# A wider pitch for the rows of the weight array: 4352 bytes in place of 4096

## The edit

The floats per row in the array become 1024 + 64 = 1088, so rows lie 4352 bytes apart. The three buffers in SBUF no longer take their size from `HU` and keep 1024 floats. `weight_stream` is not edited, and makes the wider array because it takes `HU`; the 64 floats at the end of each row hold zeros and are never read. The array in device memory grows from 298 to 316 MB a core.

```diff
@@ -46,7 +46,7 @@
 NB = 512
 PK = 2
-HU = PK * NB
+HU = PK * NB + 64
@@ -301,9 +301,9 @@
     raw_at = spot[0]
-    RW = [sb(f"RW{i}", [P, HU]) for i in range(RAW)]
-    WL = [sb(f"WL{i}", [P, HU], F32R, at=raw_at + 4 * HU * i) for i in range(RAW)]
-    WH = [sb(f"WH{i}", [P, HU], F32R) for i in range(HIS)]
+    RW = [sb(f"RW{i}", [P, PK * NB]) for i in range(RAW)]
+    WL = [sb(f"WL{i}", [P, PK * NB], F32R, at=raw_at + 4 * PK * NB * i) for i in range(RAW)]
+    WH = [sb(f"WH{i}", [P, PK * NB], F32R) for i in range(HIS)]
```

## The computation

```python
mod = jnp.dot(jax.nn.silu(c), w_ada[l]) + b_ada[l]       # 2048 x 12288
h = rmsnorm(x, g_mix[l]) * (1 + sc1) + sh1
z = jnp.dot(h, w_in[l])                                  # 2048 x 3856
...                                                      # three mixers give mix
x = x + g1 * jnp.dot(mix, w_out[l])                      # 2048 x 2048
h2 = rmsnorm(x, g_ffn[l]) * (1 + sc2) + sh2
gate, up = jnp.split(jnp.dot(h2, w_gu[l]), 2, axis=-1)   # 2048 x 11264
x = x + g2 * jnp.dot(jax.nn.silu(gate) * up, w_down[l])  # 5632 x 2048
```

## Where the time went without the edit

| | us |
|---|---|
| median of three runs | 995.64 (995.54 to 995.97) |
| profiled execution | 997.57 |
| its span, slowest core (core 7) | 995.7 |
| spans of the 8 cores | 982.0 to 995.7 |
| PE busy on core 7 | 860.1 (86%) |
| DVE busy | 643.7 (65%) |
| ACT busy | 486.3 (49%) |
| moved by DMA | 302.96 MB, mean 304 GB/s |

### One profiled run, no edit

How to read it: one execution, slowest core, us unless ns; L and a number is a source line. 1 busy time by engine, 2 the same in 40 slices (tenths; PEclk the granted TensorE clock), 3 DMA queues, 4 the chain that set the end, 5 groups by cost and what they waited for, 6 DMA issues and landing times.

```text
span 995.7 us, 11543 instructions; the slowest of 8 cores (982.0 to 995.7 us)
## 1 busy us (share of the span) xinstructions
PE 860.1 (86%) x4343; PEld 502.0 (50%) x4343; DVE 643.7 (65%) x754; ACT 486.3 (49%) x593; POOL 49.6 (5%) x55
## 2 busy tenths in 40 slices
PE   0677778999999888998879899999989999989986
PEld 0133446878776633535346455545544555545543
DVE  5334434676777246344378688878777888877875
ACT  2112123412131166335266477767666677676764
POOL 4000000000000030100014000000000000000000
PEclk9868889999999988998989899999999999999998
DMA  8999999999999896897899999999999999999994
GB/s 285 325 332 330 333 289 304 283 314 310 292 329 282 275 283 221 245 277 232 250 300 345 297 333 334 337 328 328 331 334 329 339 327 340 328 320 312 341 332 145
DMA packets 86450, 302.96 MB, mean 304 GB/s; under 512 B 9922, under 2 KB 12255, under 8 KB 86190
## 3 DMA queue, kind: packets, MB, share of 16 engines
q1 hardware_dynamic: 84650, 297.41, 92.7%
q0 software_dynamic: 1456, 4.57, 1.8%
q10 hardware_dynamic: 288, 0.23, 0.1%
HBM read 300.31 MB, written 1.93 MB: 304 GB/s over the span
## 4 chain that ended last, share of the span: by engine, by line
PE 49%; DMA 33%; DVE 9%; ACT 4%; issue 3%; SPq 1%; ACTq 0%; DVEq 0%
DMA RW<-in_weights 33%; PE PB L1337 13%; PE PB L1338 12%; PE PB L1339 12%; PE PB L1262 4%; ACT WH L618 3%; DVE WL L891 3%; DVE AD L912 2%; PE PB L1300 1%; SPq L519 1%; DVE WX L891 1%; PE PB L1534 1%; PE PB L1387 1%; DVE X L1110 1%; PE PB L1395 1%
## 5 line engine op out<-in xcount | busy, mean ns | idle before, releaser
L618 ACT ACTIVATE WH<-RW 128x1024 fp32r<-128x1024 f32 (+2 forms) x376 | 385.4, 1032 | 304.7 <-DMA RW<-in_weights 294.6
L891 DVE TENSOR_TENSOR WL<-RW,WH 128x1024 fp32r<-128x1024 f32 (+1 forms) x338 | 411.5, 1229 | 155.6 <-ACT WH L618 151.7
L1337 PE MATMUL PB<-WH,H2H 128*68 128x512 f32 x352 | 142.9, 406 | 13.3 <-DVE WL L891 12.6
L1338 PE MATMUL PB<-WH,H2L 128*68 128x512 f32 x352 | 139.0, 395 | 0.0
L1339 PE MATMUL PB<-WL,H2H 128*68 128x512 f32 x352 | 139.0, 395 | 0.0
L1262 PE MATMUL PB<-RW,CS 128*32 128x512 f32 x640 | 99.6, 704 | 44.7 <-DMA RW<-in_weights 44.7
L1337 PE MATMUL PB<-WH,HH 128*128 128x388 f32 (+1 forms) x272 | 96.3, 354 | 0.1
L1338 PE MATMUL PB<-WH,HL 128*128 128x388 f32 (+1 forms) x272 | 93.8, 345 | 0.0
L1339 PE MATMUL PB<-WX,HH 128*128 128x388 f32 x256 | 88.1, 344 | 0.0
L1337 PEld LDWEIGHTS PB<-WH,H2H 128*68 128x68 f32 x352 | 48.7, 138 | 71.7 <-DVE WL L891 46.2
L1337 PE MATMUL PB<-WH,AH 128*68 128x512 f32 x176 | 71.1, 404 | 12.1 <-DVE WL L891 11.9
(11 more groups left out here) (242 smaller groups left out, 806.4 us busy)
## 6 DMA issues: line engine op xcount, KB each, us to landing
RW<-in_weights SPq DMA_DIRECT2D x520, 512.0 KB, 9.6
RW<-in_weights SPq DMA_DIRECT2D x32, 388.0 KB, 9.5
RW<-in_weights SPq DMA_DIRECT2D x16, 384.0 KB, 7.5
XP<-in_x_t SPq DMA_DIRECT2D x4, 896.0 KB, 12.4
XO<-in_x_own_t SPq DMA_DIRECT2D x1, 664.0 KB, 4.7
G<-in_b_g SPq DMA_DIRECT2D x1, 512.0 KB
SS<-in_gla_state POOLq DMA_DIRECT2D x1, 512.0 KB, 9.2
G<-in_b_g POOLq DMA_DIRECT2D x1, 512.0 KB, 12.1
```

Source lines behind the costliest of these rows:

```text
L618: a.activation(WH[s % HIS][:, 0:w], RW[n % RAW][:, 0:w], ACT.Copy).then_inc(S["w_hi"], 1)
L891: d.tensor_tensor(low(n)[:, 0:w], RW[n % RAW][:, 0:w], WH[s % HIS][:, 0:w].bitcast(F32), ALU.subtract)\
L1337: e.matmul(out, h[:, k, cols], wh, start=first, stop=False)
L1338: e.matmul(out, l[:, k, cols], wh, start=False, stop=False)
```

## Expected

Weight loads were taken to set the pace for 550 us, with PE sharing 200 us. All terms were 0 us: 997.57 + 0, less 1.9 for the median of runs, gave 996 us, range 983 to 1014 (0.8 within).

## Timing with the edit

Faster: a run takes 0.53% less time than it did.

The changed kernel takes 991.45 us (median of 17 runs; 996.1 for 17 runs of the kernel before beside it). The ratio is 0.9947 with a 95% interval of 0.9928 to 0.9966: about 5 us faster, and the interval leaves out 1. The profiled execution took 990.31 us. The instructions of both kernels stand in the same order on every engine; only the addresses of the loads differ.

What follows compares the result with a forecast made beforehand.

Steps and rivals of the forecast that it cites:

- What bounds the kernel: Weight loads set the pace for 550 us (50 to 150, 500 to 950); 200 us are shared with PE.
- Parts 1 to 3: Whole weight stream: same instructions, gapped loads issued at no extra cost, same 568 x 128 data packets; 0 us each.
- Part 4: Time per weight packet: 187 to 199 ns, hardly following its bytes; 198 ns kept from 500 to 950 us, so 0 us.
- Crossings: Weight rows: 15 of 16 now cross a 4096-byte boundary, none before; taken as 0 us.
- The rule weighed at part 4: Weight loads: skill says partition rows a large power of two apart (512 KiB and up) copy slowly; contiguous case taken, 0 us.
- The small faster rival: Narrow-panel stretches, 50 to 350 us: gaps at one place crowd the rest, 4352 spreads them; 981 to 992 us; chance 0.22.
- The sign given for it: From 150 to 350 us: a rate above 300 GB/s, with the FFN's unchanged, would show the small gain.
- The slower rival: All weight loads: skipped addresses cost 1.7 to 6.6% of rate, +9 to +38 us, 1008 us most likely; chance 0.33.
- the large gain: All weight loads: engines stop colliding in memory; 5% of rate gives 27 us, 969 us; chance 0.08.
- The 48 ns of waiting: FFN weight packets: some 48 of 198 ns wait on something outside the core's program.
- the likeliest case, no change: Whole kernel: the wider pitch leaves the time at 996 us, own range 993.5 to 998; chance 0.37.

Runs made afterwards that it cites:

- the run with whole panels alone: Against the kernel before, only the 520 panels read as full 4096-byte rows get rows 4352 bytes apart; the 48 narrow stay at 4096: ratio 0.9997 (0.9976 to 1.0018).

## Review

### Why the prediction was wrong, step by step

- **What bounds the kernel** held: the FFN goes at the rate of the loads, and 429 us from its start to the end stayed 429 us because that rate hardly moved (330 to 332 GB/s over the eight cores from 500 to 950 us).
- **Parts 1 to 3** (instructions, issue, packets: 0 us each) held: same order on every engine, an issue of 328 ns as before, 84650 packets, 297.41 MB.
- **Part 4 is the step that failed.** It put one time on a packet, 187 to 199 ns, from four stretches of core 7 in which narrow and whole packets were mixed, and concluded that a packet's time hardly follows its bytes or its address. Alone, narrow packets take 150 to 155 ns and whole ones 197 to 200. In the kernels with narrow rows at 4096, those of 3104 bytes took 166 to 173 ns, and at 4352 155 to 163. The mixed means could not show this. From 200 to 350 us 20 of 85 loads are narrow, so 14 ns on their packets move the mean by 3. From 150 to 200 us, where most loads are narrow, core 7 was an outlier: its 3072-byte packets took 176 ns against 159 over the eight cores, and the mean of all packets over eight cores is 180, not 187. For the 520 whole panels the value taken, 0 us, was right (0.9997); it was carried over to the 48 narrow ones, which alone gave 0.9958, some 4 us.
- **Crossings** of a 4096-byte boundary, at 0: right within 0.2%, together with the gaps behind whole rows (the run with whole panels alone).
- **The rule weighed at part 4**, DMA: Bandwidth & Descriptors, Latency and other measured facts, of the Trainium skill: its advice on pitches at powers of two was set aside because the panels of before were contiguous. The 48 narrow ones were not: 3104 bytes were read of each 4096. The traces agree with the advice to pad or to lay tiles out contiguously (0.9958 padded; 0.9976 tight, where the interval touches 1), here at a pitch of 4096, far below the 512 KiB of that entry, and with 256 bytes of padding.
- **The small faster rival** happened, in the panels that it named and by their pitch; its picture of a crowded part of the memory is not shown. Its price was 15 us at most, half of that likely, 989 us; measured 991.45. The term mis-sized is the rate: it let the narrow stretches reach the 20.66 GB/s an engine of the others, and on the slowest core after they reached 15.65 MB / (0.982 x 800 us) = 19.9 and 44.07 MB / (0.904 x 2400 us) = 20.3. From 200 to 350 us, put at up to 9.6 us, PE was busy 93%, so the shorter packets became idle time of the DMA engines (0.95 to 0.93 over the eight cores) and no rate (299 to 298). The sign given for it, a rate above 300 from 150 to 350 us, could not tell: over the eight cores it was 300.5 before and is 301.6 after.
- **The slower rival** and **the large gain** fell with the run of the whole panels alone. The slower rival's slopes came from the same mixed stretches as part 4. The 48 ns of waiting that the large gain would have shrunk are 37 by the packet records of the FFN (mean 196, median 159), and the mean after is 197.

The range held the time; the likeliest case, no change, did not.

### What to carry to other kernels

Split a mean time per DMA packet by packet size, and look at all cores, before concluding from it: a mean over mixed sizes hides a loss in the rarer one. Where short rows are read out of a longer pitch that is a power of two (here 3104 bytes at 4096 and 8192), try a pitch off it, or tight rows; rows that filled their pitch of 4096 needed nothing. Faster loads in a stretch where PE is busy came back here mostly as idle DMA time, so price them by that stretch's own slack.

### What the runs showed of the hardware that was not expected

With whole and narrow loads of 512 and 388 KB by turns (narrow rows at 4352) and all 8 cores loading, a core gets 221 GB/s with 2 loads in flight, 278 with 3, 315 to 324 with 4, 330 with 5 and with 6, and 332 with 9: here five loads were enough. A 4096-byte packet takes 159 ns in the median and 196 in the mean in the FFN: about 85 of 100 stay within 10 ns of the median, and the rest take longer, one in twenty over 430 ns.
